# One indirect transfer of a U row and a V row side by side for the latents' experts

## What was changed

The host lays each expert's U row and V row side by side in a third array, `expert_uv`, so that a row is 8 KB. For the latents, POOL issues one indirect transfer per place that brings both rows into one buffer of a pair (`uv`, 8 KB per partition). There are six of these. In layer 1 a seventh (`uvbuf_low`) is there from place 0 and four more, in the weight slots, from place 64 on (`JOINED`); ahead of place 64 of each kind POOL waits once until the last query matmul is done. A buffer is free again when the matmuls of its place are done (`s_pv`); `pair_plan` gives the order. The context keeps its two gathers.

The groups of four are gone for the latents. ACT does each place alone: gelu of one column, drain, an activation that multiplies by the weight (`coef_lat`), drain, and one diagonal matrix. There are two diagonal matrices in all (`DIAGS`), so that ACT makes the one of place p when the matmuls of place p - 2 are done; eight columns (`ARAWS`) let DVE's dots run ahead of that. DVE loses `coefficients` for the latents. The due time of a place's sums on PE is now 3.0 after that of its dot. Before, group n's was 8 after `lat_place(4n + 4)`.

```diff
-U_RING, V_RING = (4, 6), (4, 4)
+U_RING, V_RING = 4, 4
+PAIRS = 6
+JOINED = ((), ((0, 1), (64, SLOTS)))
+DIAGS = 2
+ARAWS = 8
-def lat_added(n):
-    return lat_place(GS * n + GS) + 8.0
+def lat_added(p):
+    return lat_place(p) + 3.0
+    out["expert_uv"] = np.concatenate([f["expert_u"], f["expert_v"]], 2)
...
+            def gather_latents(l):
+                for p in range(NT[LAT] * PICKS):
...
+                    if (p, SLOTS) in JOINED[l]:
+                        hold(pool, s_qm, 2 * (2 * l + LAT + 1) * PH)
+                    buffer, freed_by = PAIR_PLAN[l][p]
+                    if freed_by is not None:
+                        hold(pool, s_pv[LAT], place_of(l, LAT) + freed_by + 1)
+                    pool.indirect_dma_start(uv[buffer][:, :, :].rearrange("p a d -> p (a d)"), None, uv_rows, bass.IndirectOffsetOnAxis(
+                        ap=peer[LAT].idx[:, p // PICKS, p % PICKS:p % PICKS + 1], axis=0)).then_inc(s_guv[buffer], 16)
...
             def latent_sums(l):   # ACT
-                    gelu(l, s, n)
-                    act.wait_ge(s_coef, l * groups + n + 1)
-                    if n >= 2:
-                        act.wait_ge(s_pv[s], l * NT[s] * PICKS + (n - 1) * GS)
-                    for j in range(GS):
-                        last = af(diag[n % 2][:, j, :], ident, ACT.Copy, scale=coef[n % 3][:, j:j + 1])
-                    last.then_inc(s_diag, 1)
+                    act.wait_ge(s_dot[s], p0 + p + 1)
+                    af(gel_lat[:, c:c + 1], araw_lat[:, c:c + 1], ACT.Gelu_apprx_tanh)
+                    act.drain()
+                    af(coef_lat[:, c:c + 1], gel_lat[:, c:c + 1], ACT.Copy, scale=peer[s].wts[:, t, w:w + 1])
+                    act.drain()
+                    if p >= DIAGS:
+                        act.wait_ge(s_pv[s], p0 + p - DIAGS + 1)
+                    af(diag[p % DIAGS][:, :], ident, ACT.Copy, scale=coef_lat[:, c:c + 1]).then_inc(s_diag, 1)
...
             def latent_sums(l):   # PE
-                    pe.wait_ge(s_diag, l * groups + n + 1)
-                        pe.wait_ge(s_gv[s][r % V_RING[s]], gathered(V_RING[s], r))
+                    pe.wait_ge(s_guv[buffer], PAIR_LANDED[l][p])
+                    pe.wait_ge(s_diag, p0 + p + 1)
```

More of the change, by code:

```diff
@@ L226, in unit_piece, with exp_place, pair_plan, pair_landings @@
     return start + 1.5, (length - 4) / PIECES[UNITS[LAT][u][2]][0]
-def exp_group(u):
+def exp_place(u):
     first, pace = unit_piece(u)
-    return -int(-(first + pace * PIECES[UNITS[LAT][u][2]][1] - 6.0) // GS) + 1
-EXP_AFTER = {exp_group(u): u for u in range(1, len(UNITS[LAT]))}
-def lat_added(n):
-    return lat_place(GS * n + GS) + 8.0
+    return -int(-(first + pace * PIECES[UNITS[LAT][u][2]][1]) // 1) + 1
+EXP_AFTER = {exp_place(u): u for u in range(1, len(UNITS[LAT]))}
+def lat_added(p):
+    return lat_place(p) + 3.0
+def pair_plan(l):
+    free, before, plan = [(n, None) for n in range(PAIRS)], PAIRS, []
+    for p in range(NT[LAT] * PICKS):
+        for at, more in JOINED[l]:
+            if p == at:
+                free = [(before + n, None) for n in range(more)] + free
+                before += more
+        buffer, freed_by = free.pop(0)
+        free.append((buffer, p))
+        plan.append((buffer, freed_by))
+    return plan
+PAIR_PLAN = [pair_plan(l) for l in range(DEPTH)]
+def pair_landings():
+    landed, values = {}, []
+    for plan in PAIR_PLAN:
+        values.append([])
+        for buffer, _ in plan:
+            landed[buffer] = landed.get(buffer, 0) + 16
+            values[-1].append(landed[buffer])
+    return values
+PAIR_LANDED = pair_landings()
 def ctx_place(l, p):
@@ L337, in build @@
     coef = [place(f"coef{i}", [P, GS]) for i in range(3)]
+    araw_lat, gel_lat, coef_lat = [place(f"{name}_lat", [P, ARAWS]) for name in ("araw", "gel", "coef")]
     wts_ctx = place("wts_ctx", [P, NT[CTX], PICKS])
@@ L448, in build @@
     peer[LAT].idx = place("idx_lat", [P, NT[LAT], PICKS], U32, at=e)
-    xnat0 = place("xnat0", [P, KC, P], at=e)
-    peer[LAT].u = [place(f"ubuf{i}_lat", [P, D], at=e) for i in range(U_RING[LAT])]
-    peer[LAT].v = [place(f"vbuf{i}_lat", [P, D], at=e) for i in range(V_RING[LAT])]
-    diag = [place(f"diag{i}", [P, GS, P], at=e) for i in range(2)]
+    uv = [place(f"uvbuf{i}", [P, 2, D], at=e) for i in range(PAIRS)]
+    diag_at = [zone + 24576]
+    diag = [place(f"diag{i}", [P, P], at=diag_at) for i in range(DIAGS)]
+    assert diag_at[0] <= area[CTX].end
+    uv.append(place("uvbuf_low", [P, 2, D], at=q))
+    xnat0 = place("xnat0", [P, KC, P], at=[zone + 20480])
+    assert q[0] <= zone + 20480
+    uv += [place(f"uvbuf_slot{i}", [P, 2, D], at=[slots_at + i * SLOT]) for i in range(SLOTS)]
     assert e[0] <= end, (e[0], end)
@@ new lines, in gather_latents @@
+            def gather_latents(l):
+                for p in range(NT[LAT] * PICKS):
+                    if p in UNIT_AT[LAT]:
+                        hold(pool, s_idx, unit_no(l, LAT) + UNIT_AT[LAT][p] + 1)
+                    if l == 0 and p in LATE_KEYS_AT:
+                        if LATE_KEYS_AT[p] == 0:
+                            hold(pool, s_x1[CTX], 2 * KC)
+                        load_keys(1, CTX, [LATE_KEYS_AT[p]] if LATE_KEYS_AT[p] else [0, 1])
+                    if p in KEYS_AT:
+                        load_keys(l, LAT, [KEYS_AT[p]])
+                    if (p, SLOTS) in JOINED[l]:
[5 more added lines that the diff above has]
+                        ap=peer[LAT].idx[:, p // PICKS, p % PICKS:p % PICKS + 1], axis=0)).then_inc(s_guv[buffer], 16)
@@ L1099, in latent_sums @@
                 for half in range(2):
-                    yield lat_added(groups) + 4.0 * half
+                    yield lat_added(places) + 4.0 * half
                     t = NT[s] - 1
@@ L1753, in latent_sums @@
             def latent_sums(l):
-                s, groups, per_tile = LAT, NT[LAT] * PICKS // GS, PICKS // GS
+                s, places = LAT, NT[LAT] * PICKS
                 yield from choose(l, s, 0, clock(LAT_CHOOSE, LAT_CHOOSE_PACE))
                 picking, due = iter(()), None
-                for p in range(NT[s] * PICKS):
+                for p in range(places):
                     t = p // PICKS
```

171 lines of the change are left out of this document (76 added, 95 removed).

## What the kernel has to compute

```python
def block(args):
    xb, ib, wb = args                     # 128 tokens, their experts, their weights
    a = jax.nn.gelu(jnp.einsum('nd,nhkd->nhk', xb, expert_u[ib]).astype(jnp.float32))
    coef = (wb * a).astype(xb.dtype)
    return jnp.einsum('nhk,nhkd->nd', coef, expert_v[ib])
```

## Baseline

| What | us |
|---|---|
| median of three runs | 4938.96 (4937.1 to 4948.52) |
| span of the profiled execution | 4933.1 |
| latent places of layer 0, first gather to last sum | 1089.9 to 2692.6 |
| latent places of layer 1, first gather to last sum | 3454.8 to 4906.0 |

### Profiler output for the unedited kernel

The page is one execution under the profiler, slowest core; times in us unless marked ns, Lnnn a source line. Parts: engine busy times, 40 slices in busy tenths (PEclk is TensorE's granted clock), DMA queues, the critical chain, the costliest instruction groups (busy, mean ns, idle before and its releaser), DMA issues.

```text
span 4933.1 us, 40947 instructions
## 1 busy us (share of the span) xinstructions
PE 3932.0 (80%) x11544; PEld 1863.3 (38%) x11544; DVE 3078.9 (62%) x6951; ACT 1199.2 (24%) x2524; POOL 2831.9 (57%) x2642
## 2 busy tenths in 40 slices
PE   5798889889777777788776787999787777777776
PEld 3674444334333333344342454444332222222222
DVE  8637898775556556555655777852557566566653
ACT  2433333211223222232111343231112111111111
POOL 0001556317677677777766444630767777777775
PEclk8798889999999999999999898999999999999999
DMA  8653889758999999999988766962889999999997
GB/s 306 230 180 144 295 312 389 272 199 318 345 365 358 356 379 379 379 400 400 380 327 336 254 230 238 369 242 79 313 333 379 367 384 383 370 398 383 389 392 299
DMA packets 425891, 1585.40 MB, mean 321 GB/s; under 512 B 47680, under 2 KB 55360, under 8 KB 408640
## 3 DMA queue, kind: packets, MB, share of 16 engines
q0 software_dynamic: 376800, 1394.77, 74.8%
q1 hardware_dynamic: 44256, 183.81, 10.0%
q10 hardware_dynamic: 4608, 4.20, 0.3%
HBM read 1577.87 MB, written 4.72 MB: 321 GB/s over the span
## 4 chain that ended last, share of the span: by engine, by line
PE 20%; DMA 18%; issue 5%; POOL 3%; DVE 2%; ACT 1%; DVEq 1%; ACTq 0%; POOLq 0%
PE pair L744 19%; DMA vbuf_lat<-in_expert_v,idx_lat 17%; POOL ubuf_lat L709 2%; POOL vbuf_lat L716 1%; DVE acc L1747 0%; PE pair L880 0%; PE pair L885 0%; DMA ubuf_ctx<-in_expert_u,idx_ctx 0%; DVE ubuf_ctx L1698 0%; DMA ubuf_lat<-in_expert_u,idx_lat 0%; ACT L1128 0%; DVEq L1569 0%; DVE hist_lat L1566 0%; DVEq L1741 0%; ACT on_lat L1128 0%
## 5 line engine op out<-in xcount | busy, mean ns | idle before, releaser
L744 PE MATMUL pair<-vbuf_lat,diag 128*128 128x512 f32 x4096 | 2036.2, 629 | 706.6 <-DMA vbuf_lat<-in_expert_v,idx_lat 674.6
L744 PEld LDWEIGHTS pair<-vbuf_lat,diag 128*128 128x128 f32 x4096 | 731.8, 195 | 1946.4 <-DMA vbuf_lat<-in_expert_v,idx_lat 1042.3
L716 POOL DMA_INDIRECT vbuf_lat<-in_expert_v,idx_lat x1024 | 1133.9, 1107 | 464.8 <-issue 220.1
L1698 DVE CUSTOM_DVE_ANT_0 ubuf_lat<-hT,ubuf_lat 128x1024 f32<-128x1024 f32 x768 | 936.1, 1224 | 702.2 <-DMA ubuf_lat<-in_expert_u,idx_lat 698.1
L709 POOL DMA_INDIRECT ubuf_lat<-in_expert_u,idx_lat x1024 | 1089.9, 1064 | 376.8 <-issue 226.2
L744 PE MATMUL pair<-hT,slot 128*128 128x512 f32 (+1 forms) x2048 | 578.3, 442 | 24.4 <-DVE hT L1428 15.9
L1128 ACT ACTIVATE diag<-cst,coef 128x128 f32<-128x128 f32 x1024 | 326.6, 390 | 1004.4 <-DVE coef L1704 1000.4
L709 POOL DMA_INDIRECT ubuf_ctx<-in_expert_u,idx_ctx x256 | 292.3, 1142 | 482.7 <-DVE araw L1698 307.3
L1698 DVE CUSTOM_DVE_ANT_0 ubuf_lat<-xnat,ubuf_lat 128x1024 f32<-128x1024 f32 x256 | 312.0, 1224 | 250.4 <-DMA ubuf_lat<-in_expert_u,idx_lat 248.3
L744 PEld LDWEIGHTS pair<-hT,slot 128*128 128x128 f32 x2048 | 319.2, 196 | 275.4 <-issue 262.4
L1128 ACT ACT_TABLE_LOAD x318 | 408.0, 1283 | 31.9 <-DVE mT_lat L1592 15.2
(11 more groups left out here) (313 smaller groups left out, 3148.7 us busy)
## 6 DMA issues: line engine op xcount, KB each, us to landing
slot<-in_w_query SPq DMA_DIRECT2D x32, 1024.0 KB, 5.6
modw<-in_w_mod_turned POOLq DMA_DIRECT2D x28, 1024.0 KB, 5.7
slot<-in_w_qk SPq DMA_DIRECT2D x16, 1024.0 KB, 6.8
slot<-in_w_v SPq DMA_DIRECT2D x16, 1024.0 KB, 5.9
slot<-in_w_r SPq DMA_DIRECT2D x16, 1024.0 KB, 7.9
wraw<-in_w_zg SPq DMA_DIRECT2D x32, 512.0 KB, 6.5
wraw<-in_w_zf SPq DMA_DIRECT2D x32, 512.0 KB, 6.5
wraw<-in_w_gla_out SPq DMA_DIRECT2D x32, 512.0 KB, 6.5
```

The lines of the kernel that those rows point to most:

```text
L716: pool.indirect_dma_start(peer[s].v[n % ring_v][:, :], None, v_rows, bass.IndirectOffsetOnAxis(ap=index[:, p // PICKS, p % PICKS:p % PICKS ...
L744: return pe.matmul(out, lhsT, rhs, start=first, stop=last)
L1698: v.tensor_tensor_reduce(rows_of, x, rows_of, 1.0, 0.0, ALU.mult, ALU.add, araw[n % 3][:, p % GS:p % GS + 1]).then_inc(s_dot, 1)
```

## A guess before measuring

POOL's issuing, not the DMA engines, was taken to bound layer 1's quiet part. Terms -104 - 17 - 91 + 6 = -206 from 4933.1 gave 4727, and 4733 with the median 5.9 above its profile; range 4630 to 4875 us.

## On the chip

The edit saved 5.1% of the run time.

The changed kernel takes 4697.58 us (median of 4 runs, 4696.48 to 4699.42) against 4943.74 for the kernel before on the same chip: a ratio of 0.949, 95% interval 0.947 to 0.951, 246 us less. The prediction was 4733. The profiled execution of the changed kernel spans 4697.6 us, that of before 4933.1.

The account below looks back on a forecast made before the run.

Parts of the forecast that it names:

- POOL as the bound: Quiet part of layer 1 (3650 to 4895 us): POOL's issuing, 2.75 us a place, sets the rate of 381 GB/s, not DMA.
- Part 1: One issue per place in layer 1's quiet part: 8 KB issue between 0.94 and 2.20 us, taken as 1.10, 1.43 with gap.
- Part 2: Quiet part of layer 1: DMA engines at 416.7 GB/s take 1141 us for 1245, -104, bounds -13 to -113.
- Part 3: Six pair buffers: a buffer's round takes 11.0 us against 15.1 us of transfers, so 4.1 us to spare keeps DMA full.
- Part 4: First 64 places of layer 1 (3453 to 3650 us): PE bounds at 160.5 us; half its idle time goes, -17.
- Part 5: Layer 0 (1097 to 2690 us): transfers 1395 us plus 107 of exposed pauses, 1502, -91, between -198 and +16.
- The quarter of the pauses: Layer 0: of 427 us of ACT's and PE's other work, 107 us leave the DMA engines idle; bounds none and half.
- Part 6: End of each layer: the last place runs dot, gelu, coefficient and diagonal after its landing, +3 us per layer, +6.
- DMA at its limit at 382 GB/s: Rival: random rows give only 382 GB/s, 420 comes only with SP's weight loads; about 4925 us, chance 0.10.
- Half of the pauses exposed: Rival: up to half of layer 0's pauses leave DMA idle, +16 there instead of -91; 4840 us, chance 0.20.
- ACT in step with PE at full price: Rival: every pause of layer 0 is paid in full, 427 us, making the kernel slower; 5053 us, chance 0.08.
- the large gain: Rival: nearly no pause exposed in layer 0 and 8 KB rows at 420 GB/s or above; 4634 us, chance 0.20.

## Looking back

### Why the prediction was right, by its own steps

**POOL as the bound.** Right, and shown from two sides: with the hold taken out of the kernel before, the same transfers go 167 us faster; with two transfers put back into the changed kernel, POOL is full again. That the issue waits for the dot is right too; the reason given for it, two inputs in SBUF, fits but isn't shown by itself.

**Part 1, the issue.** The issue of 8 KB rows takes at least 0.932 us like that of 4 KB rows, so the lower bound was the right one for the work itself. The mean came out at 1.47 to 1.50 in the quiet part, not 1.10: it now often starts on PE's release of a buffer and seems to meet the dot more often, which the runs don't separate. POOL's cost was sized too low (652 + 443 x 0.30 = 785 of 1106 us) and still doesn't decide.

**Part 2, the quiet part.** Forecast -104 at 416.7 GB/s. It ran at 416, so its 475.6 MB take 1143 us for 1245: -102. Layer 1 as a whole, first gather to last sum, lost 126 for a forecast of 118. The number is right, the reason only in part, and that 416 met 416.7 so closely is luck: the windows at 420 were read as the rate of random rows in general, and the runs show 409 to 410 as the level of gathers of 4 KB rows alone and 420 to 424 as that of one transfer of 8 KB rows a place. With 4 KB rows the term would have been 475.6 MB at 407, 1169 us, -76.
The Trainium skill, "DMA: Bandwidth & Descriptors", section "Where 436 GB/s comes from", puts the ceiling on the side of SBUF at 435 GB/s, and has the memory bind at about 358 where a transfer reads HBM. The gathers here ran at 416 in the quiet part and never above 421 over 100 us, above the one and below the other, so the trace decides for a saving near 104 and not 152.

**Part 3, the ring.** Mis-sized. The landing of a lone transfer was right to the hundredth: 5.65 us from POOL's start at 3345.38 to the dot at 3351.03, for 5.66. But the round is 12.7 us in quiet stretches and not 11.0. With four under way a landing takes 7.3 us there at the median, for 5.5 of the layer's first one, and those 1.8 us are about the difference; and the round is 14.3 in layer 0, where PE and ACT have other work too. Against 15.1 us that leaves 2.4 and 0.8 us to spare, not 4.1. In layer 1 this cost nothing, as the kernel with nothing joined shows; in layer 0 every buffer counts.

**Part 4.** Forecast -17, bounds 0 and -36. From the layer's first gather to that of place 64 it took 181.5 us (3345.4 to 3526.9), where the forecast's stretch has 195 (3454.8 to 3650): -14. But more was moved in it: 369 x 182 = 67.2 MB for 61.5, 14 us of transfers at 416.7 GB/s, which the part after it is spared. So the term was 3 us off as a time and some 14 us short as work.

**Part 5, layer 0.** Forecast 1395 + 107 for the window, and 13 for what lay around it and the later end: 1515. Measured from the first gather to the last sum: 1493. The same 581.4 MB take 1381 us at 421 GB/s, which is 14 of the 22 us; what is left beside the transfers is 112 us for the forecast's 120, ends included. The quarter of the pauses was a choice and not a result, and two errors in it met: the reserve is thinner than I had it (0.8 us for 4.1), so more of a pause should show, and yet the time came out. What the 112 us are made of is only settled in part: the table loads of the gates give about 13 of them by the profile, more diagonals (tried with five buffers) and another due time nothing, and one buffer less doubles them; how the rest divides between PE's other work, ACT's gates and the ends stays open. One gate shows how it goes. Timeline of the changed kernel from 2028.31 us:

```profile
2028.31 1.28 ACT L1175 ACT_TABLE_LOAD   x1
...
2033.98 1.28 ACT L1175 ACT_TABLE_LOAD   x1
2035.27 0.20 ACT L1175 ACTIVATE gel_lat<-araw_lat 128x1 f32<-128x1 f32 x1
...
2036.45 6.13 PE L795 MATMUL pair<-uvbuf,diag 128*128 128x512 f32 x8 [4.72 <-ACT diag L1175]
...
2041.01 0.94 POOL L767 DMA_INDIRECT uvbuf<-in_expert_uv,idx_lat  x1 [7.53 <-PE pair L795]
```

Windows of 5 us around it:

```profile
2030.00:2035.00 5.00, 1.74 (x5) 0.43 (x3) 2.48 (x8) 4.84 (x8) 0.94 (x1) 0.96 1.00 415
2035.00:2040.00 5.00, 3.55 (x5) 1.50 (x6) 2.40 (x4) 2.37 (x9) 0.00 (x0) 0.50 1.02 426
2040.00:2045.00 5.00, 5.00 (x17) 2.70 (x16) 3.65 (x15) 1.58 (x6) 1.87 (x2) 0.86 0.92 336
```

ACT makes no diagonal for 7 us, PE stands 4.72 us, no buffer comes free and POOL issues nothing for 7.53 us. The DMA engines go on from their reserve for the whole pause and dip only once, to a share of 0.92 and 336 GB/s, in the window after it: 5 us at 336 for 421 is 1.0 us lost out of a pause of 7. That is how most of a pause costs nothing. PE pays otherwise: its clock is granted at 0.50 of full, the lower of its two levels, in the window behind its idle time.

**Part 6, the ends.** +3 a layer was forecast for the last place. From its dot to the end of its sums a place now takes 4.4 us, and the landing is one of 1 MB; no row speaks against the size, and no run measured it alone.

**The sum.** -206 was forecast, -235.5 came by profile. Of the 29.5 us, 22 lie in layer 0 (14 by the rate of 8 KB rows) and 8 in layer 1 (part 4's 14 of work, less its 3 of time and part 2's 2, to within a microsecond). The term that was mis-sized is the rate of the transfers in layer 0, and the term that was wrong without harm is the ring. The 85 us of the new ring and order by themselves have no term of their own in the sum, which goes straight from POOL's pace to that of the transfers.

**The rivals.** DMA at its limit at 382 GB/s is refuted by the changed kernel's 416, and for two transfers of 4 KB rows by the 403 of the kernel before with the one-tensor dot. Its condition, that 420 only comes with SP's weight loads, does hold for 4 KB rows: by themselves they stay near 410. Half of the pauses exposed (4840) and ACT in step with PE at full price (5053) didn't come; the large gain (4634) had its rate right and its pauses wrong.

### What to carry to other kernels

When the DMA engines read as busy all the time but below a rate that they reach elsewhere in the same trace, look at the queue that feeds them: a full issuing engine looks like a DMA limit. Joining two gathers with the same index saves an issue and lengthens the row; here the saved issue is worth about half of the gain or somewhat more, the higher rate the rest. Then size the ring from a measured round (drop buffers until the pace follows them) and not from a sum of quiet rows, since the round grows with whatever shares the engines on its way, and one buffer can be worth half of the change (125 of 246 us).
